# First mixer: the clears before the first pair of chunks go from VectorE to GpSimd

**Profiler page.** One profiled execution on the slowest core, in us unless ns is written; L12 is line 12 of the kernel. 1 busy time (PEld: TensorE's weight loads), 2 busy tenths in 40 slices (PEclk: granted clock), 3 DMA queues, 4 the chain that ended last, 5 costly groups with the idle time before them and its releaser, 6 DMA issues.

```text
span 3640.9 us, 54640 instructions
## 1 busy us (share of the span) xinstructions
PE 3374.1 (93%) x23312; PEld 2262.7 (62%) x23312; DVE 1772.6 (49%) x2916; ACT 976.7 (27%) x1825; POOL 461.3 (13%) x807
## 2 busy tenths in 40 slices
PE   7989998998999998999989988888798999999999
PEld 5778877874444435877777742322345755678887
DVE  4677357742000014688885430111337688644543
ACT  3522242232100013466664021100136311320000
POOL 1133113300110000000000000000030568000000
PEclk8999999999999998999999989999998999999999
DMA  6332333158999992122012579999730222331431
GB/s 261 101 98 68 120 117 98 45 228 313 400 395 401 383 373 106 59 82 93 36 36 84 189 309 421 421 421 421 282 94 1 70 66 62 90 118 50 124 104 58
DMA packets 326114, 655.15 MB, mean 180 GB/s; under 512 B 75504, under 2 KB 253680, under 8 KB 266992
## 3 DMA queue, kind: packets, MB, share of 16 engines
q1 hardware_dynamic: 313168, 627.40, 46.8%
q0 software_dynamic: 7200, 18.35, 1.7%
q10 hardware_dynamic: 5504, 5.90, 0.5%
HBM read 622.23 MB, written 29.36 MB: 179 GB/s over the span
## 4 chain that ended last, share of the span: by engine, by line
PE 69%; DVE 12%; DMA 12%; ACT 4%; issue 2%; POOL 1%; SPq 1%; ACTq 0%; DVEq 0%; POOLq 0%
PE ps L2218 12%; PE ps L1897 11%; PE ps L1903 5%; PE ps L1489 4%; PE ps L1494 4%; PE ps L1485 4%; DMA arena<-moe_w_down 4%; DMA deep<-moe_w_down 3%; PE ps L2423 2%; PE ps L2431 2%; PE ps L2420 2%; DMA deep<-moe_w_up 2%; DVE arena L4044 2%; PE ps L1826 2%; ACT arena L2979 1%
## 5 line engine op out<-in xcount | busy, mean ns | idle before, releaser
L1897 PE MATMUL ps<-deep,arena 128*64 128x512 f32 x1664 | 385.5, 601 | 33.3 <-DMA deep<-moe_w_down 10.2
L1485 PE MATMUL ps<-h_second,w_rest 128*128 128x512 f32 (+1 forms) x1088 | 361.9, 350 | 1.8 <-DVE h_second L3308 1.5
L1897 PE MATMUL ps<-arena 128*64 128x512 f32 x1408 | 326.3, 600 | 26.2 <-DMA arena<-moe_w_down 10.3
L3734 DVE SCALAR_TENSOR_TENSOR arena<-arena,ps 128x512 f32<-128x512 f32 (+1 forms) x48 | 30.2, 656 | 597.8 <-PE ps L1897 597.8
L1897 PEld LDWEIGHTS ps<-deep,arena 128*64 128x64 f32 x1664 | 111.9, 137 | 271.8 <-issue 205.4
L1897 PEld LDWEIGHTS ps<-arena 128*64 128x64 f32 x1408 | 94.5, 137 | 225.0 <-issue 169.2
L1485 PEld LDWEIGHTS ps<-h_second,w_rest 128*128 128x128 f32 x1088 | 207.3, 191 | 30.2 <-DVE h_second L3308 3.7
L1489 PE MATMUL ps<-h_first,w_rest 128*128 128x512 f32 (+1 forms) x576 | 204.8, 371 | 1.7 <-DVE arena L3251 1.1
L4044 DVE TENSOR_TENSOR arena<-arena,ps 128x512 f32<-128x512 f32 x86 | 58.4, 687 | 258.0 <-ACT arena L3223 140.6
L2634 ACT ACTIVATE w_rest<-arena 128x1024 fp32r<-128x1024 f32 (+1 forms) x88 | 124.9, 1440 | 102.1 <-DMA arena<-w_in 76.5
L1218 POOL TENSOR_TENSOR w_rest<-arena,w_rest 128x1024 fp32r<-128x1024 f32 (+1 forms) x38 | 110.1, 2922 | 252.7 <-DVE h_rest L4044 161.6
(11 more groups left out here) (592 smaller groups left out, 7052.0 us busy)
## 6 DMA issues: line engine op xcount, KB each, us to landing
deep<-moe_w_up SPq DMA_DIRECT2D x73, 1024.0 KB, 10.0
deep<-moe_w_gate SPq DMA_DIRECT2D x68, 1024.0 KB, 11.5
deep<-moe_w_down SPq DMA_DIRECT2D x67, 1024.0 KB, 9.6
arena<-moe_w_down SPq DMA_DIRECT2D x61, 1024.0 KB, 12.1
arena<-moe_w_gate SPq DMA_DIRECT2D x60, 1024.0 KB, 9.3
arena<-moe_w_up SPq DMA_DIRECT2D x55, 1024.0 KB, 10.3
arena<-ada_w SPq DMA_DIRECT2D x48, 1024.0 KB, 6.8
arena<-w_in SPq DMA_DIRECT2D x44, 512.0 KB, 4.0
```

The costliest lines, as they stand in the source:

```text
L1485: rests = lambda k: pe.matmul(out, wh[:, k, cols_], hT_lo[k][:, x], start=False, stop=(tail_from is not None and k == KD - 1))
L1897: mm = pe.matmul(ps[CAPX * h:CAPX * h + CAPX, bank, :], x, w[:, 512 * h:512 * h + 512], **flags)
```

**Old kernel.**

| | before |
|---|---|
| time, median of 3 | 3650.69 us (3645.54 to 3653.06) |
| span of the profiled execution | 3640.9 us |
| PE busy | 3374.1 us, 93% |
| DVE (VectorE) busy | 1772.6 us, 49% |
| ACT (ScalarE) busy | 976.7 us, 27% |
| POOL (GpSimd) busy | 461.3 us, 13% |
| chain that ended last, by engine | PE 69%, DVE 12%, DMA 12%, ACT 4%, issue 2%, POOL 1% |

**Task.**

```python
def step(S, inp):
    q_i, k_i, u_i, w_i, a_i, g_i = inp
    v_new = u_i - jnp.einsum('bhck,bhkv->bhcv', w_i, S)
    o = (jnp.einsum('bhck,bhkv->bhcv', q_i * jnp.exp(g_i)[..., None], S)
         + jnp.einsum('bhij,bhjv->bhiv', a_i, v_new))
    g_last = g_i[..., -1]
    S = (S * jnp.exp(g_last)[..., None, None]
         + jnp.einsum('bhck,bhcv->bhkv', k_i * jnp.exp(g_last[..., None] - g_i)[..., None], v_new))
    return S, o
...
s0 = jnp.zeros((hc.shape[0], GDN_HEADS, GDN_HEAD_K, GDN_HEAD_V), F32)
oc, sf, sb = mix(hc, s0, s0)
ox, _, _ = mix(hx, sf, sb)
```

**Patch.** GpSimd clears the two states and `oT` behind the first pair's `low_inverse`, once for each group of heads, and raises `mask_done`. VectorE's clears of `oT`, `S` and `rY` are left out, the last without a replacement. TensorE's first product with a state and VectorE's first addition to `oT` wait for GpSimd's signal, and three later waits on the same semaphore count two more.

```diff
@@ gpsimd
                 for n in range(hg * PAIRS, (hg + 1) * PAIRS):
                     low_inverse(n)
+                    if n % PAIRS == 0:
+                        pool.wait_ge(s.ada_cols, ADA_GDN[hg][5] + 1)
+                        for d in range(2):
+                            g.do(pool.memset(S[d], 0.0))
+                        g.do(pool.memset(oT, 0.0), s.mask_done)
                 for item in (("gz", hg, 0), ("gz", hg, 1), ("gout", hg, 0)):
                     chunk_rest(item)
@@ tensor, key_states
                     if p:
                         pe.wait_ge(s.r_state, 2 * (n - 1) + u + 1)
                     else:
+                        pe.wait_ge(s.mask_done, MASKS + hg + 1)
                         pe.wait_ge(s.r_kvs, 2 * n + u + 1)
@@ tensor, later
-            pe.wait_ge(s.mask_done, MASKS + 10)
+            pe.wait_ge(s.mask_done, MASKS + 10 + GH // HG)
@@ vector, recurrence
                 dve.wait_ge(s.gp_act, 24 * hg + 24)
-                v.do(dve.memset(oT, 0.0))
-                for d in range(2):
-                    v.do(dve.memset(S[d], 0.0))
-                    v.do(dve.memset(rY[d], 0.0))
                 for p in range(PAIRS):
...
+                    if p == 1:
+                        dve.wait_ge(s.mask_done, MASKS + hg + 1)
                     if p:
                         states(p - 1, 0)
@@ vector, later
-                dve.wait_ge(s.mask_done, MASKS + 1 + l)
+                dve.wait_ge(s.mask_done, MASKS + GH // HG + 1 + l)
...
-            dve.wait_ge(s.mask_done, MASKS + 10)
+            dve.wait_ge(s.mask_done, MASKS + 10 + GH // HG)
```

**Predicted.** The prediction took each recurrence as a latency-bound chain of small products and VectorE operations. Gains of 0 and 2 us, with up to 1 more from stalls, made 2.7 us: 3648 us, between 3642 and 3653.

**Outcome.** Run time stayed within half a per cent, up by 0.19%.

| | before | after |
|---|---|---|
| time, median of 20 | 3648.76 us | 3653.98 us |
| ratio | | 1.0019, 95% interval 1.0011 to 1.0026 |
| span of the profiled execution | 3640.9 us | 3655.6 us |
| mean granted TensorE clock in it | 0.969 | 0.965 |

The account below looks back on a forecast made before the run.

Parts of the forecast that it names:

- 0 in group one: First recurrence: VectorE's four-column copy comes earlier but waits for the same remainder end, 326.7, so the lead is about 0.
- 2 in group two: Second recurrence: collisions with GpSimd's remainders lie a little otherwise, so a gain of 2 us.
- 0.7 from stalls that fall better: Both recurrences: stalls that fall better give up to 1 us more, bringing the summed gain to 2.7 us.
- The clears were on the path: Before the first pair: VectorE's clears stand on the chain of waits; removing them gains 4.8 us, twice makes 9.5.
- The loop of stores and small inverses: Pair 4: SyncE and GpSimd's loop does not move, leaving at most 3.9 of the 4.8 us lead.
- The meeting with the remainders: First recurrence, pair 4: VectorE's earlier copy waits for GpSimd's weight remainder; lead about 0, loss up to 1.6 us.
- The longer stall: First recurrence: the second remainder may start 3.2 us earlier, at 326.66, causing a stall of up to 4.5 us.
- The 2.9 us stall: First recurrence, at 331.34: VectorE's state scaling beside the second remainder; this stall is traded for one of up to 4.5.
- GpSimd's clears are nearly free: Between GpSimd's first small inverse and the second one's blocks it idles some 20 us; its clears should cost little.
- The strongest other way: Both recurrences lose 1.6 us by the longer stall, convolutions 2 us each: 7.2 us slower, 3657.9 us; slower has chance 0.06.

**Why the prediction was wrong.**

The prediction was 3648 us, between 3642 and 3653: a gain of 2.7 us on the 3650.69 known then, made up of 0 in group one, 2 in group two and 0.7 from stalls that fall better. The kernel became slower by 0.19% (0.11 to 0.26%), 3653.98 us against 3648.76.

The change is in a mixer that runs two recurrences (a group of four heads each) of six pairs of chunks. In the fifth pair they meet GpSimd's remainders, subtractions on 128x2048 weights of 4.5 us each.

**The cause of the measured outcome.** Without VectorE's clears each recurrence runs ahead, and VectorE's fifth pair falls into two remainders of GpSimd that now follow each other without a gap. In group one a copy of four columns lasted 9.34 us instead of 0.64, TensorE stood for 8.8 us and then ran its next products at half its clock, which cost 2.1 us in this group and 2.2 in the other. Group one became 4.0 us longer and group two 0.9, 4.8 us in all, which lies within the 4.0 to 9.5 us that the ratio gives. With only the second remainder held back until VectorE had left that pair's decays, the kernel took 0.9994 of the time before (0.9983 to 1.0006) instead of 1.0019, and the groups together gave back 3.9 of the 4.8 us. With the clears done by both engines the recurrences were as long as before, 159.9 and 159.8 us against 159.7 and 159.9, so it is the lead that does the harm, and not GpSimd's work. No run took the half clock away alone; its share is read from the rows.

**The clears were on the path: right, but undersized.** The prediction took the 4.8 us that the clears lasted, 9.5 in all. The lead behind the first pair was 7.4 us in group one and 7.6 in group two. (The state products of the first pair's first direction start 24.1 us behind the first level product after the change and 31.5 before; those of the second direction in group two, 26.0 and 33.6.) The clears had also kept TensorE idle for 5.3 us, and its granted clock had been 0.50 behind that. Windows view of the kernel before (the last three numbers are the granted clock, the DMA share and GB/s): in the stretch behind the clears, and just after it.
```profile
207.00:209.80 2.80, 2.80 (x52) 2.80 (x54) 0.95 (x4) 0.00 (x0) 2.17 (x9) 0.50 0.02 6
210.00:213.00 3.00, 2.58 (x54) 2.33 (x50) 1.62 (x5) 0.00 (x0) 2.33 (x9) 1.00 0.00 0
```
With the change the same products run at full clock:
```profile
201.40:204.00 2.60, 2.48 (x78) 2.42 (x80) 1.43 (x6) 0.00 (x0) 0.60 (x1) 1.00 0.30 32
```

**The loop of stores and small inverses gives part back: right.** The prediction said that the loop in which SyncE stores matrices and GpSimd inverts their small blocks does not move, and that at most 3.9 us of lead would be left in the fifth pair. SyncE saw the store that counts there 108.8 us behind the first level product, and 109.1 before. In group one TensorE waited 0.83, 0.62, 1.08 and 0.60 us for matrix stores, 3.1 us together, and VectorE reached the fifth pair's state subtraction 4.1 us ahead. In group two the waits were 1.2 us, and it arrived 6.0 us ahead. That is a loss of gain only; it makes nothing slower.

**The meeting with the remainders: the step that failed.** The prediction had the mechanism and both ends of it: the copy would come when the first remainder starts, and ScalarE, moving too, would let the second start 3.2 us earlier, right behind the first. It priced this for group one as a stall of up to 4.5 us traded for one of 2.9, a loss of up to 1.6, and then entered 0 in its sum. Measured were 4.0 us of loss, and the terms are these:

- The longer stall came in full. The copy waited for both remainders, and VectorE was free at 332.0 us, 133.3 behind the first level product where it had been 128.7: 4.6 us later than before, near the 4.5 priced at most. It fell on the copy and not on an operation behind it.
- The 2.9 us stall that fell away gave back 2.4. From the state's scaling to the next pair's first masked level VectorE took 4.8 us before (331.34 to 336.17) and 2.4 after (338.80 to 341.21); the rest went mainly into a wait of 0.40 us for TensorE.
- TensorE's clock was not in the sum at all. After 8.8 us without work it was granted 0.50, and 16 products took 3.78 us instead of 2.05. From their start to the first state product it took 4.9 us (332.79 to 337.70) instead of 2.8 (327.46 to 330.24), 2.1 us more.

The next pair's first masked level, in VectorE's timeline before and after:
```profile
336.17 0.75 DVE L3480 TENSOR_TENSOR arena<-ps,g_level_masks 128x256 f32<-128x256 f32 x2
```
```profile
341.21 0.89 DVE L3486 TENSOR_TENSOR arena<-ps,g_level_masks 128x256 f32<-128x256 f32 x2 [0.40 <-PE ps L1639]
```

4.6 less 2.4 and with 2.1 more make 4.3 us; in the last pair 0.4 came back (341.21 to 362.32 against 336.17 to 357.66), which leaves the 4.0 measured. Without the clock the loss would have been near 1.9 us, an estimate from these rows and close to the 1.6 that the prediction priced and left out.

The Trainium skill says, in "SBUF — State Buffer", section "Who interferes with whom", that GpSimd and VectorE share a pair of ports as an exclusive lock and that the loser fully blocks; by that rule the trace agrees, as the copy's end, 332.01, is that of the second remainder, 331.98. The section gives the pair to whoever issues first; here the copy's record starts 0.35 us ahead of the first remainder's (322.67 against 323.02), and the copy waited all the same. In "TensorE: Matmul & The Clock Gate", Part 1, it says that an idle array runs at 1.2 GHz, half of its full clock; the trace agrees, with 0.50 granted behind the wait.

**Group two: a gain of 2 us was forecast, a loss of 0.9 came.** The prediction gave no working for this figure. There the copy waited for the first remainder and the operation behind it for the second. VectorE's timeline after the change:
```profile
695.74 3.86 DVE L3522 COPY arena<-arena 128x4 f32<-128x4 f32 x1
699.63 4.95 DVE L3524 TENSOR_TENSOR arena<-arena 128x512 f32<-128x512 f32 x1
```
And TensorE's query products, before and after:
```profile
700.12 2.05 PE L1711 MATMUL ps<-arena 128*128 128x128 f32 x16 [1.73 <-DVE arena L3518]
```
```profile
704.64 3.79 PE L1717 MATMUL ps<-arena 128*128 128x128 f32 x16 [7.61 <-DVE arena L3524]
```
They started 131.1 us after the first level product, and 131.2 before: the whole lead of 6.0 us was spent. Behind the 7.6 us of idling they ran at half the clock, and the state products came 5.0 us after them instead of 2.8, 2.2 us more. What fell away later (VectorE's table for a later pair had stood 3.98 us beside the second remainder) gave part of this back, and the group ended 0.9 us later.

**GpSimd's clears are nearly free: right.** They took 3.6 us behind the first small inverse, where GpSimd had idled. They did hold up a convolution of VectorE, 3.82 us instead of 0.62, but with both engines clearing the recurrence started as early as before.

**The strongest other way** was a loss of 7.2 us, with a chance of 0.06 for a slower kernel: 1.6 us in each group by the longer stall, and 2 us each by convolutions that GpSimd's clears hold up. It had the stall right and comes nearer to the measured loss than the forecast does, but in part by luck: the convolutions' 4.0 us did not come, and the 4.3 us of the half clock were not in it.

**What stays open:** how much of the interval above 4.8 us is the change's, and how differences in the mixer reach the total. With the remainders held until the last pair, the kernels with and without the change differ by 5.3 us in the recurrences and not in the total, and without the change this hold makes the way to the first expert product 6.7 us longer while the total stays at 0.9998 of before (0.9986 to 1.0009).

**What to carry to other kernels.**

Before an operation is taken off a critical path, lay the timeline of every other engine's fixed work under the new, earlier times: a lead is cut by a loop that does not move, and costs time where it leads into long operations that hold the engine up. Two operations of GpSimd of 4.5 us each that came to stand back to back held VectorE for 9.3 and 8.8 us here, and the stall cost more than its length: behind it TensorE ran at half its clock, another 2.1 and 2.2 us. Where VectorE is bound by latency, GpSimd's long work can be timed by a signal from VectorE rather than by the end of GpSimd's own work; one such wait gave back 3.9 of the 4.8 us here.

**What was not expected of the hardware.**

- A VectorE copy of 128x4 elements that came as GpSimd's first remainder began (0.35 us ahead of it in the records) did not run between two GpSimd operations that follow each other: it took 9.34 us in group one, and in group two, with the same two operations behind each other (8.99 us), 3.86 us, where it was the next operation that waited for the second.
- TensorE's granted clock fell to 0.50 behind an idle time of 8.8 us, and also behind the 5.3 us of the clears before the change. Behind an idle time of 4.4 us, with the second remainder held back, the same 16 products took 3.18 us, between the 2.05 and the 3.78 us at the two levels.
- Of 20 executions of one kernel, those with a mean granted clock 0.001 lower were 2.0 us longer, so two single profiles as far apart in it as the two here (0.969 and 0.965) differ by 8 us by this slope, an estimate, more than the effect of this change.
